# Four of the output-projection tiles move between the last key heads

### What is the reference?

```python
h = x
hn = rms_norm(h, norm_mix[i])
proj = hn @ w_in[i]
qa, ka, va, qb, kb, vb, qi, ki, wi = jnp.split(proj, offs, axis=-1)
...
out_a = chunked_relpos_attention(qa, ka, va, rel_bias[i])
...
out_b = dsa_attention(qb, kb, vb, qi, ki, wi)
h = h + jnp.concatenate([out_a, out_b], axis=-1) @ w_out[i]
h = h + peer_ffn(rms_norm(h, norm_ffn[i]), peer_query[i], peer_sub_keys[i], peer_u[i], peer_v[i])
gate = jax.nn.sigmoid(rms_norm(h, norm_ple[i]) @ ple_gate[i])
h = h + gate * (p[i] @ ple_proj[i])
```

### What was edited?

`OUTA_AFTER` says behind which key head an out tile stands in the list of tiles, so in the order of loading. Tiles 1 and 2 now stand behind key head 13, and 3 and 4 behind key head 14; TensorE runs them there, after the sums and the rotation of the head before. Behind key head 15 only tiles 5, 6 and 7 are left, with tile 5 where tile 1 was.

```diff
-OUTA_AFTER = {12: range(0, 1), 15: range(1, 8)}
+OUTA_AFTER = {12: range(0, 1), 13: range(1, 3), 14: range(3, 5), 15: range(5, 8)}
...
                     pe.wait_ge(mix_ready, 1)
-                    output(0)
+                if h < NH - 1:
+                    for k in OUTA_AFTER.get(h, ()):
+                        output(k)
 
             key_sums(15)
-            output(1)
+            output(5)
             key_rotated(15)
-            output(2)
-            output(3)
             key_scales(1, 4)
             pe.wait_ge(k_roped, 8)
             scores(2)
             scores(3)
-            output(4)
-            output(5)
             output(6)
             probs_transpose(1, 3)
             output(7)
```

### What does the profiler show before the change?

The page is one execution under the profiler, slowest core; times in us unless marked ns, Lnnn a source line. Parts: engine busy times, 40 slices in busy tenths (PEclk is TensorE's granted clock), DMA queues, the critical chain, the costliest instruction groups (busy, mean ns, idle before and its releaser), DMA issues.

```text
span 560.5 us, 7204 instructions; the slowest of 8 cores (553.5 to 560.5 us)
## 1 busy us (share of the span) xinstructions
PE 340.3 (61%) x2642; PEld 205.4 (37%) x2642; DVE 172.7 (31%) x296; ACT 86.4 (15%) x186; POOL 212.7 (38%) x149
## 2 busy tenths in 40 slices
PE   2699998979999998997655000000001566656594
PEld 2677867749889893862102000000000000000120
DVE  1900611140322554101000788777775000000101
ACT  3633224233212332110011000000001000000001
POOL 0974756606203651000000167789776332320000
PEclk9999998988898999996675555555555755555586
DMA  8999999999979999999999999999999999999994
GB/s 239 344 339 337 333 351 318 326 336 340 330 246 305 337 345 326 333 341 311 339 341 343 347 326 341 330 340 345 340 341 339 326 335 345 340 341 340 339 326 148
DMA packets 27348, 182.82 MB, mean 326 GB/s; under 512 B 3313, under 2 KB 3857, under 8 KB 6321
## 3 DMA queue, kind: packets, MB, share of 16 engines
q1 hardware_dynamic: 17810, 114.97, 61.2%
q0 software_dynamic: 9216, 67.11, 35.2%
q10 hardware_dynamic: 288, 0.27, 0.2%
HBM read 182.09 MB, written 0.26 MB: 325 GB/s over the span
## 4 chain that ended last, share of the span: by engine, by line
DMA 48%; PE 30%; POOL 8%; issue 6%; DVE 4%; ACT 2%; SPq 1%; DVEq 0%; ACTq 0%; POOLq 0%
DMA later<-in_v,expert_index 15%; DMA stage<-in_u,expert_index 9%; DMA ring<-in_w_query 8%; DMA ring<-in_w_k 8%; PE bank L1011 5%; DMA later<-in_w_proj 5%; PE bank L954 4%; PE bank L950 4%; PE bank L951 3%; PE bank L891 3%; POOL later L376 3%; PE bank L1035 3%; POOL stage L376 3%; POOL w_lo L399 2%; DMA gains<-in_gains 2%
## 5 line engine op out<-in xcount | busy, mean ns | idle before, releaser
L1183 PE MATMUL bank<-later,work 128*32 128x512 f32 x160 | 36.1, 1001 | 146.6 <-DVE work L858 125.8
L399 POOL TENSOR_TENSOR w_lo<-ring,w_hi 128x512 fp32r<-128x512 f32 (+1 forms) x68 | 89.0, 1330 | 84.3 <-ACT w_hi L433 83.1
L950 PE MATMUL bank<-x_hi,w_hi 128*128 128x256 f32 x256 | 67.0, 293 | 6.4 <-ACT w_hi L433 3.5
L891 PE MATMUL bank<-ring,own_t 128*32 128x512 f32 x416 | 60.3, 703 | 16.7 <-DMA ring<-in_w_query 14.3
L1183 PEld LDWEIGHTS bank<-later,work 128*32 128x32 f32 x160 | 4.8, 138 | 177.3 <-issue 177.3
L376 POOL DMA_INDIRECT later<-in_u,expert_index x20 | 38.7, 1937 | 72.5 <-DVE expert_index L842 62.5
L951 PE MATMUL bank<-x_lo,w_hi 128*128 128x256 f32 x256 | 65.3, 287 | 0.0
L950 PEld LDWEIGHTS bank<-x_hi,w_hi 128*128 128x128 f32 x256 | 50.1, 196 | 9.1 <-issue 9.0
L433 ACT ACTIVATE w_hi<-ring 128x512 fp32r<-128x512 f32 (+1 forms) x68 | 38.6, 611 | 90.3 <-DMA ring<-in_w_k 57.8
L951 PEld LDWEIGHTS bank<-x_lo,w_hi 128*128 128x128 f32 x256 | 50.2, 196 | 0.1
L853 DVE SCALAR_TENSOR_TENSOR later<-later,work 128x2048 f32<-128x2048 f32 x20 | 45.7, 2292 | 13.7 <-DMA later<-in_u,expert_index 13.4
(11 more groups left out here) (205 smaller groups left out, 360.0 us busy)
## 6 DMA issues: line engine op xcount, KB each, us to landing
ring<-in_w_k SPq DMA_DIRECT2D x16, 1024.0 KB, 22.3
ring<-in_w_q SPq DMA_DIRECT2D x16, 1024.0 KB, 24.5
ring<-in_w_query SPq DMA_DIRECT2D x16, 1024.0 KB, 23.1
ring<-in_w_v SPq DMA_DIRECT2D x12, 1024.0 KB, 20.0
ring<-in_w_out SPq DMA_DIRECT2D x11, 1024.0 KB, 17.4
ring<-in_w_gate SPq DMA_DIRECT2D x9, 1024.0 KB, 29.3
ring<-in_w_idx SPq DMA_DIRECT2D x16, 520.0 KB, 15.2
later<-in_w_v SPq DMA_DIRECT2D x3, 1024.0 KB, 10.5
```

What stands on the lines that cost most here:

```text
L399: nc.gpsimd.tensor_tensor(WL[:, u, 0:n], w, WH[:, u, 0:n].bitcast(F32), ALU.subtract).then_inc(lo_ready, 1)
L891: ins = mm(blocks(bank, b), lhsT, w[:, BW * b:BW * (b + 1)], start=first, stop=last)
L950: mm(dst, WH[:, u, c], XH[:, k, :], start=k == 0, stop=False)
L1183: ins = mm(blocks(PEERBANK, b), DG[:, g, :], PICKED[pick_slot(n)][:, BW * b:BW * (b + 1)], start=g == 0, stop=g == PICKS - 1)
```

### How fast was the old version?

| | |
|---|---|
| time, median of 3 runs | 559.27 us (558.45 to 560.02) |
| the profiled execution's own time | 562.14 us |
| its span on the slowest core (core 0) | 560.5 us |
| spans of the eight cores | 553.5 to 560.5 us |
| PE busy | 340.3 us (61%) |
| POOL busy | 212.7 us (38%) |
| DVE busy | 172.7 us (31%) |
| DMA moved | 182.82 MB, mean 326 GB/s |
| chain that ended last | DMA 48%, PE 30%, POOL 8%, issue 6% |

### Faster or slower?

Run time stayed within half a per cent, up by 0.45%.

The changed kernel took 562.16 us (median of 20 runs, 561.22 to 564.42), the kernel before 559.76 us (20 runs beside them). The ratio is 1.0045, with a 95% interval of 1.0035 to 1.0054: slower by 2.4 us, or 0.45%. Runs in which the cores of one die were held to a lower clock are left out of the ratios.

A forecast was written before the change was run, and what follows sets the result against it. The prediction took the weight stream, 333 to 346 GB/s, as the bound: 4.1 us of idling less perhaps 0.4 us of backlog, so 559.3 + 3.7 = 563.0 us, range 560.5 to 564.8, slower 0.80.

The forecast's parts named there:

- The release moves by 4.0 to 4.3 us: Four out tiles at 1.00 us each on busy TensorE move the release from about 209.9 to 214 us.
- Loading the key heads' tiles later costs nothing: Tiles k14 and k15 load later, by two and four tiles, but well before their heads; no time added.
- the ring gains nothing by the earlier use: Using out tiles earlier gains no loading time: the tile after the three value tiles still needs the release.
- No backlog is left: Before the change, about 0.7 us is lost already at the release; perhaps 0.4 us of backlog offsets the 4.1 us.
- the way to no loss: Queue holds 1 MB or more at the release, hiding 3 of 4 us: 560.3 us; within 0.3% had chance 0.16.
- The stretch behind the last key head keeps its length: Up to the weighted inputs at 223.83 us, a VectorE and ScalarE chain; removing four outputs from its gaps changes nothing.
- Everything behind the wait for the query tiles hangs on the stream: From 251.47 us TensorE waits for query tiles, 16.68 us at once; what the stream idles, the end loses.

### Why was the prediction right, and where it was off?

**The cause: four outputs now stand ahead of the release of the memory that holds the split weights, and the weight stream runs dry until it comes.** The prediction said so, and it is shown. The release is the moment in which SyncE may issue the first tile into `later`, the memory under the split weights; it is measured from the issue of value tile v12, which waits for work that the change leaves alone. The distance grew from 21.2 to 25.3 us on the cores with the same granted clock, the time in which the stream idled, from 8 us before the release to 6 us after it, from 0.5 to 2.5 us on these cores, and the kernel's time by 2.4 us. With the four outputs cut to a quarter of their columns and all else unchanged, the distance was 22.8 us, the idle time 0.3 us, and the time within 0.13% of before (interval -0.07% to 0.34%), while the full change beside it took 0.36% more.

**The release moves by 4.0 to 4.3 us: right.** It moved by 4.1 us on the four cores whose clock was the same before and after. An out tile costs TensorE 1.0 us there although its products are only 32 columns wide: the four blocks run side by side. With three of the four blocks left out, a pair of outputs took 1.90 us against 1.92. The Trainium skill has the configuration (TensorEngine Tiling (Array Packing), Available Configurations: 128 x 32 gives four tiles of the array); by that page the trace agrees.

**Loading the key heads' tiles later costs nothing, and the ring gains nothing by the earlier use: right.** With the order of loading of before and the outputs run early, the distance was the same 25.3 us and the stream idled 1.6 us; with the new order of loading and outputs a quarter as wide it idled 0.3 us.

**"No backlog is left", so 3.7 of the 4.1 us are lost: this term was mis-sized; 2.4 us were lost, so about 1.7 us were hidden instead of 0.4.** The backlog is the tiles that are issued and not yet moved when the release comes. The prediction named such a backlog as the way to no loss, and it was there in part. It read its absence from a stream that sagged to 283 and 291 GB/s around the release, on one core of one execution. That was the slowest core. On this core (core 0, before) the granted clock was 0.81 to 0.82 from 140 to 155 us, and also here, which is neither of TensorE's two levels:

```profile
175.00:180.00 5.00, 5.00 (x125) 4.76 (x118) 1.14 (x3) 0.28 (x1) 0.00 (x0) 0.81 1.03 333
```

The release came at 209.96 us there. On core 2 of the same execution the clock was 1.00 in both stretches, the release came at 204.59 us, and the stream idled 0.2 us around it, against 1.0 us on core 0. The eight cores idled 0.2 to 2.3 us. But the choice of the core is not the whole error. A small sag doesn't say that the queue is empty: with the release 1.6 us and 2.1 us later than before (four narrow outputs ahead of it, or only two full ones) the stream idled 0.3 and 0.6 us, about as much as the 0.5 us of before. (These two are of other chips than the first; with the release 4.1 us later the idle time was nearly the same on two chips, 2.5 and 2.3 us.)

| what stands ahead of the release | release later by, us | stream idle, us | ratio to before |
|---|---|---|---|
| four outputs, a quarter as wide | 1.6 | 0.3 | 1.0013 |
| two outputs | 2.1 | 0.6 | 0.9994 |
| four outputs, the changed kernel on two chips | 4.1 | 2.5 and 2.3 | 1.0045 and 1.0036 |
| four outputs, loaded in the old order | 4.1 | 1.6 | 1.0008 |
| four outputs, one block of four | 4.1 | 1.9 | 1.0011 |
| seven outputs | 6.7 | 4.5 | 1.0059 |

The second, fourth, fifth and last rows are of one further chip. Their intervals are wide, some 0.3% to either side, and the mean of the eight cores' spans says more there: 0.2 us longer than before (known to 0.4) with the release 2.1 us later, 1.1 and 1.0 us at 4.1, 3.1 us at 6.7. So the first two microseconds of delay showed no loss, and of what follows a part is paid: at 4.1 us about 1 us by this measure, and 1.8 us on the chip of the narrow outputs. Why the same delay cost less on one chip isn't known. The same overrating made the forecast for seven outputs (5.4 us) too large: 3.3 us were measured.

The idle time doesn't count the whole loss, as the stream also moved less for some microseconds after the hole (242 GB/s from 216 to 218 us, core 2, at a share of 1.01). From 8 us before the release to 16 us after it, a core's DMA moved 8.01 MB before and 7.15 MB after, as a mean of the eight cores. By an estimate from these figures, the 0.86 MB are 2.6 us at the 334 GB/s of before, close to the 2.4 us of the time. But with seven outputs ahead of the release a core moved 6.32 MB there, against 7.96 MB with two on the same chip: 4.9 us by the same estimate, where the mean span was 2.9 us longer. So not all that the stream misses is missing at the end, and what makes up for the rest stays open.

**The stretch behind the last key head keeps its length, as the outputs stood in its gaps: wrong, at no cost.** It grew by 4.0 us. From the first tile issued into `later` to the last transpose before out 8 were 36.6 us before (209.96 to 246.59, core 0), and 40.6 us after (209.60 to 250.19, core 2). Timeline of TensorE before, core 0 (start, duration, and in brackets the idle time before it):

```profile
215.47 1.13 PE L978 MATMUL bank<-const,work 128*128 128x128 f32 x8 [0.49 <-DVE work L662]
216.53 1.07 PE L989 MATMUL bank<-stage,work 128*32 128x256 f32 x16
...
221.34 0.41 PE L998 MATMUL bank<-const,work 128*128 128x128 f32 x2 [1.17 <-DVE work L760]
...
223.83 7.14 PE L1011 MATMUL bank<-work,stage 128*128 128x256 f32 x32
```

and in the changed kernel, core 2:

```profile
215.11 2.05 PE L978 MATMUL bank<-const,work 128*128 128x128 f32 x8 [2.34 <-DVE work L662]
217.09 1.68 PE L989 MATMUL bank<-stage,work 128*32 128x256 f32 x16
...
222.52 0.66 PE L998 MATMUL bank<-const,work 128*128 128x128 f32 x2 [2.89 <-DVE work L760]
...
225.92 8.49 PE L1011 MATMUL bank<-work,stage 128*128 128x256 f32 x32
...
250.19 0.41 PE L1021 MATMUL bank<-const,work 128*128 128x128 f32 x2 [0.54 <-ACT work L498]
```

The outputs had filled the gaps of the chain through VectorE and ScalarE, and that reading held: the key scales began 5.51 us after the release in both. But without the outputs TensorE waits 2.34 and 2.89 us where it had waited 0.49 and 1.17. Around the first of these waits its granted clock falls, to 0.50, the lower level (1.2 GHz), from 216 to 218 us, and is 0.67 as a mean of the ten microseconds after; before, it stayed at 1.00, the upper level (2.4 GHz), through all of this. So the key scales took 2.05 us instead of 1.13, the scores 1.68 instead of 1.07, the first weighted inputs 8.49 instead of 7.14, and the output ahead of them 1.94 instead of 1.07, together 3.75 of the 4.0 us. The Trainium skill tells of the same two levels and that an idle array drops to the lower (TensorE: Matmul & The Clock Gate, What's actually happening); the trace agrees.

It cost nothing, because behind this stretch TensorE waits for the stream anyway. The chain of waits that ended last in the changed kernel, core 2:

```profile
251.34 7.11 PE bank L891 x64
...
272.45 28.16 DMA ring<-in_w_query
```

**Everything behind the wait for the query tiles hangs on the stream: right.** On the chain, TensorE's wait for query tiles began later than before, at 272.45 us instead of 251.47, but it came all the same and ended at nearly the same time (300.6 us, and 300.2 before); and from 230 to 300 us the DMA share was 0.98 to 1.02 in every stretch of 10 us, on core 0 before and core 2 after. The 4 us that the chain lost fell into that waiting. Nor does the lower clock explain the slower kernel: with the narrow outputs the clock fell as well (0.50 from 214 to 216 us), and the time was that of before within its noise.

### What carries over to other kernels?

In a kernel bound by its stream, ask of any work that is moved not whether its engine has room there, but whether a release of memory stands behind it. Here the four outputs filled gaps behind the last release for free, and ahead of it they delayed the loads. Size the loss as the delay less what the queue still holds at the release. A stream that sags by a tenth there doesn't show an empty queue: count the tiles that are issued and not yet moved, or move the release by a microsecond or two and see whether the idle time grows. Read it on several cores, the fast ones too. And to shorten matmuls that share the array side by side, cut their columns of data, not the number of blocks.

### What did the runs show that was not expected?

Four matmuls of 128 x 32 weights on different columns of the array took no longer than one: 1.92 us for two outputs of four blocks in the changed kernel, 1.90 us for two of one block, each 512 columns of float32 wide; with 128 columns and all four blocks 0.64 us.

Chips differ more than the change: the kernel before took 559.76 us on one, 567.67 and 567.24 us on the two others. From 300 to 500 us, at a DMA share of 0.99 to 1.00, a core's DMA moved 337 to 339 GB/s in the first profile and 333 to 337 in those of the other chips, and up to 150 us 323 to 328 against 316 to 322.

The same work was done at different granted clocks in one execution, and on the same die: before, cores 0 and 1 had 0.82 from 140 to 155 us and 0.81 from 175 to 185 us, and cores 2 and 3 had 1.00. Core 0's release came 5.4 us after core 2's (209.96 against 204.59 us), a larger distance than the change made; that the clock made all of it is likely and wasn't tested.
